# Where a two-layer decoder kernel's buffers lie in SBUF: from 32-byte to 64-byte lines

**Profile.** The page is one execution under the profiler, slowest core; times in us unless marked ns, Lnnn a source line. Parts: engine busy times, 40 slices in busy tenths (PEclk is TensorE's granted clock), DMA queues, the critical chain, the costliest instruction groups (busy, mean ns, idle before and its releaser), DMA issues.

```text
span 1361.5 us, 19494 instructions
## 1 busy us (share of the span) xinstructions
PE 1343.3 (99%) x8456; PEld 1199.3 (88%) x8456; DVE 931.2 (68%) x1015; ACT 651.7 (48%) x667; POOL 66.0 (5%) x59
## 2 busy tenths in 40 slices
PE   7999999999999999999999999999999999999998
PEld 7888889998999988888888888899989999888886
DVE  5665567898985575555675555768999657765555
ACT  4444446485554444444454444545746444444442
POOL 2970000000000000000000000000000000000000
PEclk9999999999999999999999999999999999999999
DMA  8555555444355545656556555456434555555552
GB/s 301 186 187 187 187 183 164 144 154 125 124 156 186 185 149 192 186 188 190 178 180 191 186 185 186 147 159 187 125 115 134 186 186 171 169 186 186 185 186 93
DMA packets 178244, 234.63 MB, mean 172 GB/s; under 512 B 5808, under 2 KB 152880, under 8 KB 178032
## 3 DMA queue, kind: packets, MB, share of 16 engines
q1 hardware_dynamic: 177920, 231.68, 53.4%
q0 software_dynamic: 240, 1.71, 0.3%
HBM read 232.33 MB, written 1.05 MB: 171 GB/s over the span
## 4 chain that ended last, share of the span: by engine, by line
PE 96%; DVE 3%; ACT 1%; DMA 0%; issue 0%; DVEq 0%; SPq 0%
PE ps L1362 21%; PE ps L1373 21%; PE ps L1298 13%; PE ps L1300 12%; PE ps L1299 12%; PE ps L1361 9%; PE ps L1365 1%; PE ps L1518 1%; PE ps L1320 1%; DVE xpair L860 1%; PE ps L1327 1%; PE ps L1536 1%; DVE xf L872 1%; PE ps L1556 1%; PE ps L1566 1%; PE ps L1561 1%
## 5 line engine op out<-in xcount | busy, mean ns | idle before, releaser
L779 DVE TENSOR_TENSOR wlo<-raw,whi 128x2048 fp32r<-128x2048 f32 (+3 forms) x221 | 493.9, 2258 | 133.7 <-ACT whi L490 133.5
L490 ACT ACTIVATE whi<-raw 128x2048 fp32r<-128x2048 f32 (+3 forms) x221 | 414.8, 1879 | 171.4 <-DMA raw<-ffn_w_gate 114.4
L1362 PE MATMUL ps<-xpair,whi 128*128 128x512 f32 x1216 | 422.3, 397 | 0.0
L1361 PE MATMUL ps<-xpair,wlo 128*128 128x256 f32 x1064 | 296.9, 279 | 0.0
L1298 PE MATMUL ps<-xpair,whi 128*128 128x256 f32 (+1 forms) x960 | 274.9, 286 | 0.0
L1299 PE MATMUL ps<-xpair,whi 128*128 128x256 f32 (+1 forms) x960 | 271.6, 283 | 0.0
L1300 PE MATMUL ps<-xpair,wlo 128*128 128x256 f32 (+1 forms) x960 | 271.6, 283 | 0.0
L1362 PEld LDWEIGHTS ps<-xpair,whi 128*128 128x128 f32 x1216 | 220.6, 188 | 42.7
L1361 PEld LDWEIGHTS ps<-xpair,wlo 128*128 128x128 f32 x1064 | 200.6, 189 | 6.9
L1298 PEld LDWEIGHTS ps<-xpair,whi 128*128 128x128 f32 (+1 forms) x960 | 179.6, 187 | 2.8 <-issue 1.2
L1299 PEld LDWEIGHTS ps<-xpair,whi 128*128 128x128 f32 (+1 forms) x960 | 179.7, 187 | 2.2 <-issue 1.0
(11 more groups left out here) (227 smaller groups left out, 1726.4 us busy)
## 6 DMA issues: line engine op xcount, KB each, us to landing
raw<-w_in SPq DMA_DIRECT2D x60, 1024.0 KB, 5.2
raw<-ffn_w_up SPq DMA_DIRECT2D x44, 1024.0 KB, 5.4
raw<-ffn_w_down SPq DMA_DIRECT2D x44, 1024.0 KB, 4.9
raw<-ffn_w_gate SPq DMA_DIRECT2D x43, 1024.0 KB, 5.4
raw<-w_br SPq DMA_DIRECT2D x12, 1024.0 KB, 5.1
raw<-w_out SPq DMA_DIRECT2D x8, 1024.0 KB, 4.8
raw<-mla_w_uq SPq DMA_DIRECT2D x4, 576.0 KB, 3.9
raw<-mla_w_ukv SPq DMA_DIRECT2D x2, 1024.0 KB, 4.9
```

The costliest lines, as they stand in the source:

```text
L490: act.activation(whi[:, n % RING, 0:size_of(n)], raw[:, n % RING, 0:size_of(n)], ACT.Copy).then_inc(w_hi, 1)
L779: dve.tensor_tensor(w_low(n), raw[:, n % RING, 0:size_of(n)], whi[:, n % RING, 0:size_of(n)].bitcast(F32), ALU.subtract).then_inc(w_lo, 1)
L1361: pe.matmul(ps[:, bank, 0:SEQ], wl[:, kk, cols], xhi[:, kk, :], start=False, stop=False)
L1362: last = pe.matmul(ps[:, bank, :], wh[:, kk, cols], xpair[:, kk, :, :], start=kk == 0, stop=kk == KC - 1)
```

**Old kernel.**

| | before |
|---|---|
| median time of 3 runs | 1362.99 us |
| the profiled execution's own time | 1363.81 us |
| its span | 1361.5 us |
| granted TensorE clock, mean share of full speed | 0.998 |
| TensorE matmul busy | 1343.3 us (99%) |
| TensorE weight load busy | 1199.3 us (88%) |
| VectorE busy | 931.2 us (68%) |
| ScalarE busy | 651.7 us (48%) |
| DMA from HBM | 232.33 MB |

**Computes.**

```python
def _swiglu(x, w_gate, w_up, w_down):
    return (jax.nn.silu(x @ w_gate) * (x @ w_up)) @ w_down

def _hybrid_mixer(x, pos, w_in, ...):
    z = x @ w_in
    ...  # MLA attention, mLSTM and retention from the columns of z: y_mla, y_mlstm, y_ret
    gate = jax.nn.sigmoid(gl.reshape(b, s, N_BRANCH, D_MODEL) + gate_b)
    merged = (gate[:, :, 0] * (y_mla @ w_br_mla)
              + gate[:, :, 1] * (y_mlstm @ w_br_mlstm)
              + gate[:, :, 2] * (y_ret @ w_br_ret))
    return merged @ w_out

for l in range(DEPTH):          # DEPTH = 2
    x = _layer_norm(DN_ALPHA * x + 0.5 * _swiglu(x, ffn1...), ln1...)
    x = _layer_norm(DN_ALPHA * x + _hybrid_mixer(x, ...), ln2...)
    x = _layer_norm(DN_ALPHA * x + 0.5 * _swiglu(x, ffn2...), ln3...)
```

**Modification.**

`region` rounds its start up to a 64-byte line, and `sb` does so for buffers of at least 512 bytes per partition; smaller ones stay on 32-byte lines. The constants `cst` are 3079 floats, 12,316 bytes, which ended on an odd multiple of 32 bytes; so `par_all`, `tables`, `raw` and `wlo`, `whi`, `xpair` and `xf`, which follow, began 32 bytes past a 64-byte line. Now they begin on one. The small tiles behind `xf` take 416 bytes, which brought `r_u2`, `r_rows`, `r_y`, `r_b` and the regions after them, with all that lies in them, onto 64-byte lines already in the kernel before. No instruction is added or taken away, and no size changes.

```diff
+LINE = 64
...
-    at = [nc.sbuf_base + 31 & ~31]
+    at = [nc.sbuf_base]
...
     def sb(name, shape, dt=F32):
-        t = place(name, shape, dt, at[0])
-        at[0] += 4 * int(np.prod(shape[1:])) + 31 & ~31
+        nbytes = 4 * int(np.prod(shape[1:]))
+        t = place(name, shape, dt, region(nbytes, LINE if nbytes >= 512 else 32))
         return t
 
-    def region(nbytes):
-        start = at[0]
-        at[0] += nbytes
+    def region(nbytes, line=LINE):
+        start = at[0] + line - 1 & -line
+        at[0] = start + nbytes
         return start
```

**Forecast.** The prediction took TensorE as the bound, 96% matmuls on the chain that ended last; some 7,160 matmuls at 3.1 ns gave 22 us, cut to 19 us, so 1344 us, 8 times in 10 between 1331 and 1361.

**Outcome.** The edit hardly moved the run time (-0.31%).

The kernel after the change took 1358.93 us, the median of 8 runs (1358.51 to 1359.51), beside 1363.14 us (1362.76 to 1364.14) for the kernel before in 8 runs: a ratio of 0.9969, 95% interval 0.996 to 0.9978. It is 4.2 us faster, 0.3%, where 19 us were forecast. In the profiled executions the span fell from 1361.5 to 1356.6 us.

What follows compares the result with a forecast made beforehand.

Steps and rivals of the forecast that it cites:

- The loss that was feared for the 1,216 matmul pairs of `paired`: Shifted ring, x and regions worsen TensorE reads beside VectorE writes: 2.5 ns each, 3 us, 1366 us; slower by over 0.2%: 0.05.
- I take 3.1 ns for each matmul as what the moving operand's misplacement costs: TensorE matmuls whose moving operand lies 32 bytes off a 64-byte line were each taken to lose 3.1 ns.
- The sum that was built on it: Some 7,160 matmuls in features, paired, tokens and those moving whi or wlo, at 3.1 ns each: 22 us, likeliest gain 19.
- The reserve about 512 columns: Steps with 512 columns might lose less than 3.1 ns, only 256 columns being measured; 22 us became 19 us.
- The rival that was named: The 3.1 ns come from another yhi/xpair difference, such as chunk distance; time stays at 1363 us; within 0.2%: 0.18.

**Why the prediction was right and wrong.**

**The main cause.** The down projection of the FFN gained, and nothing else did, because the change moved the weight ring by 32 bytes and the hidden activation by 64, and so altered the distance in SBUF between the two operands of its matmuls. Moving the two halves of the hidden activation alone by 32 bytes, with every other matmul operand where it was, gave 1359.24 us beside 1363.03: 3.8 us, and the same ratio, 0.9969, as the change. That large buffers lie on 64-byte lines is worth nothing here: with ring and x moved onto their lines and the regions (the buffers that come last, with `hhi`, `yhi` and `mhi`) left on theirs, so that the rule of the change holds in full, the kernel took 1364.0 us beside 1363.31; with the regions pushed off their lines by 32 bytes and the ring left off its own, it took 1359.43.

**What held.** TensorE sets the time, and only its own steps could move it: the chain that ended last is 96% TensorE before and after, and the gain is 4.4 us of its steps. That the other engines follow held too; their busy times changed by half a microsecond at most. The direction was right and the range of 1331 to 1361 us holds the 1358.93, but both by luck: the gain came from a product's change of distance that the prediction did not have. With everything behind the constants moved onto the new line together, all distances kept, the kernel took 1363.4 us beside 1363.31. The loss that was feared for the 1,216 matmul pairs of `paired` did not come either: 425.7 us before, 425.5 after.

**The step that failed** is "I take 3.1 ns for each matmul as what the moving operand's misplacement costs". In one stretch of the kernel before, products that move `yhi`, on a 64-byte line, started 116.7 ns apart, and those that move `xpair`, 32 bytes off, 119.8 ns. This was read as a price of the line. But the two buffers differ in a second thing: `xpair` lies a whole multiple of 512 bytes from the weights, `yhi` 32 bytes past such a multiple. The change put `xpair` on its line and left that multiple as it was, and its steps stayed at 120.0 ns. When ring, tables and x were moved and `yhi` was not, so that it came to a whole multiple as well, the products of `yhi`, still on its own line, slowed to 120.0 ns. With the regions moved by 32 bytes, `yhi` off its line, they stayed at 117.7. The 3.1 ns belong to the distance, not to the line: as a price of the line the term measured 0, 119.5 ns a step for the 2,880 matmuls of `features` on `xpair` off the line and on it.

**The sum that was built on it**, about 7,160 matmuls at 3.1 ns, cut down to 19 us, mostly counted products whose distance the change does not touch. The products of x with a weight have both operands in the part that moved together: 2,880 in `features` and 2,432 in `paired` took 348.0 and 425.7 us before and 348.1 and 425.5 after. Of the 1,248 in `tokens`, the 1,056 of the down projection changed for the better, by some 4 ns each; the 192 of the output projection, which hold `mhi` or `mlo` still, did not, 233.0 and 233.2 ns: 32 and 64 bytes past a multiple of 512 cost the same there. The reserve about 512 columns ("need not lose as much, since only the 256-column case is measured") looked at the right gap in the evidence but from the wrong side: the 512-column down projection was the only one to gain.

**The rival that was named**, that the 3.1 ns come from another difference between `yhi` and `xpair`, was right in its first half. Its example, the distance of the chunks, was not what the runs showed, since `yhi` slowed to 120.0 ns with its chunks as they were, and its time of 1363 us left out that some other product might be moved to a better distance by chance.

**How it could have been seen in the trace of before.** Products with 512 moving columns were there at two distances from the ring: the first products of the mixer, which hold `xpair` still at a multiple of 512 bytes, with a median step of 227 ns, and the down projection with 232. All of them move the same misplaced weights. A difference of 5 ns between equally misplaced moving operands spoke against the line as the only price before anything was run. It did not by itself point to the distance: the 512-column matmuls of `paired`, also at a multiple of 512 bytes but moving x, stepped at 233 ns (mean without the longest tenth). And the one comparison that was made had two differences in it.

**What to carry to other kernels.**

When a kernel is bound by back-to-back matmuls, the place of a buffer in SBUF can be worth a few ns of each matmul: 4 to 6 of 232 in the down projection here. What to look at is the distance between the moving and the stationary operand, not the line on which each begins. It can be tried by moving one buffer by 32 bytes at a time and reading the steps between the starts of successive matmuls, whose means repeated within 0.2 ns wherever the distance was the same, far finer than the total time. And two groups of rows are a comparison only when the buffers differ in one thing; write down their addresses first.

**What the runs showed of the hardware.**

A matmul's step can depend on how far its two operands lie apart. In the down and output projections, which hold a 128x128 piece of the activation still and move 512 columns of fp32r weights, the mean step without the longest tenth was 226.6 or 226.7 ns where the distance from the weights to the activation was a whole multiple of 512 bytes, 228.5 at 448 past one, 232.3 to 233.9 at 32, 64, 96, 128, 384, 416 and 480. In the branch products, which hold the weights still and move 256 columns, the order is turned round: 120.0 ns at a whole multiple, 117.4 to 117.7 at 32 and 64, 119.5 at 96, 118.6 at 128. A period of 512 bytes fits these products; 128 does not, since 0 and 128 differ in both. A period of 256 is not ruled out: one unit of the mixer's input projection has weight rows 768 bytes long, so its 128-wide pieces lie by turns 0 and 256 past a multiple of 512 from x, and its 256-column steps are 120 ns at both.

The rule is not general. The 1,216 matmuls of `paired` with 512 columns, which hold the weight still and move x from a whole multiple of 512 bytes away, step at 233.2 ns in the kernel before, not at 226.7. Why they differ was not looked for. Nor do the runs tell the distance to the ring from that to x, as the two moved together wherever one did; that it is the ring rests on the down projection reading the ring and not x.

The Trainium skill, page "SBUF — State Buffer", section "Who interferes with whom", gives TensorE two independent SBUF read ports, one for the moving operand and one for the weight load, and says that "PE and ACT never wait on anyone". Steps that change from 233.1 to 228.9 ns (means of all 960) when the stationary operand alone moves by 32 bytes don't agree with two reads that have nothing to do with each other, and the measurement decides. The Trainium skill, page "SBUF — State Buffer", section "Specifications (TRN2)", counts SBUF lines of 16 bytes; by that a move of 32 bytes changes nothing of an operand's own place in its lines, and a run agrees: everything behind the constants moved by 32 bytes together took 1363.4 us beside 1363.31.

What stays open: why the distance matters. The weight load of the next matmul runs while the columns of this one stream, and a meeting of the two reads would fit; that is argued, no run measured it. Nor is the distance of a matmul's own operands all there is: with the regions moved by 64 bytes the 1,216 512-column matmuls of `paired` took 283.2 us for 284.8 (231.9 ns a step for 233.2, without the longest tenth), with both operands at an unchanged distance. That is one profile, and the cause was not looked for.
